# A bidirectional encoder layer on eight cores: the copies into Ucat on other engines, and four buffers in the GLU stage

**Trace summary.** The page is one execution under the profiler, slowest core; times in us unless marked ns, Lnnn a source line. Parts: engine busy times, 40 slices in busy tenths (PEclk is TensorE's granted clock), DMA queues, the critical chain, the costliest instruction groups (busy, mean ns, idle before and its releaser), DMA issues.

```text
span 6204.0 us, 54561 instructions; the slowest of 8 cores (6172.9 to 6204.0 us)
## 1 busy us (share of the span) xinstructions
PE 3280.7 (53%) x15340; PEld 1698.9 (27%) x15340; DVE 2066.3 (33%) x3825; ACT 1596.8 (26%) x2973; POOL 385.1 (6%) x515
## 2 busy tenths in 40 slices
PE   7357756324266566610143312555033288888889
PEld 7323323112133233300122211333011133333334
DVE  0034434213145445414244475232033322222222
ACT  0043324212132232301133312443033122222222
POOL 1100010010000000004422200000000000000000
PEclk9998877667555555555566655656565699999999
DMA  7652234331400210000110000000200433333332
GB/s 173 82 150 82 86 98 132 70 85 41 118 9 9 65 51 9 9 12 7 51 31 28 21 0 6 16 17 16 87 10 14 147 102 104 105 105 109 105 108 90
DMA packets 229575, 397.60 MB, mean 64 GB/s; under 512 B 75904, under 2 KB 131744, under 8 KB 226720
## 3 DMA queue, kind: packets, MB, share of 16 engines
q1 hardware_dynamic: 161792, 322.93, 16.3%
q0 software_dynamic: 67488, 71.19, 6.7%
HBM read 343.38 MB, written 82.94 MB: 69 GB/s over the span
## 4 chain that ended last, share of the span: by engine, by line
PE 42%; DMA 18%; DVE 16%; ACT 10%; issue 10%; POOL 2%; SPq 2%; DVEq 1%; ACTq 0%; POOLq 0%
PE ps_h L1366 9%; DMA Us<-ud 6%; PE ps_mm L1382 5%; PE ps_s L622 3%; PE ps_acc L674 3%; DMA w1b<-w 3%; DVE rden L690 3%; PE ps_g L968 3%; PE pj_ps L502 3%; PE pj_ps L450 2%; PE ps_bc L687 2%; PE ps_y L1134 2%; PE ps_y L1148 2%; DMA udD<-Us 2%; DMA w3b<-w 2%
## 5 line engine op out<-in xcount | busy, mean ns | idle before, releaser
L1366 PE MATMUL ps_h<-h2T,w 128*128 128x512 bf16 x2816 | 639.5, 390 | 46.2 <-ACT silu L1370 43.9
L1366 PEld LDWEIGHTS ps_h<-h2T,w 128*128 128x128 bf16 x2816 | 279.9, 100 | 401.6 <-issue 94.7
L428 PE MATMUL tp_ps<-ident_b,xn 128*128 128x128 bf16 x1152 | 128.0, 251 | 491.9 <-DVE hT L432 315.0
L626 ACT ACTIVATE pT<-ps_s 128x512 bf16<-128x512 f32 (+2 forms) x416 | 224.6, 564 | 610.1 <-PE ps_s L622 583.0
L622 PE MATMUL ps_s<-qT_all,kT_all 64*128 64x128 bf16 (+1 forms) x1184 | 283.9, 383 | 166.3 <-DMA qT_all<-qT_s 166.3
L959 PE MATMUL ps_tr<-ident_b,XE 128*128 128x128 bf16 x512 | 81.2, 286 | 432.4 <-DVE XE L923 328.2
L630 DVE TENSOR_TENSOR pTm<-pT,maskT 128x512 bf16<-128x512 bf16 (+2 forms) x416 | 159.3, 400 | 449.4 <-ACT pT L626 286.4
L1372 DVE TENSOR_TENSOR actT<-ps_h,silu 128x512 bf16<-128x512 f32 x176 | 121.7, 691 | 561.6 <-PE ps_h L1366 429.8
L1382 PE MATMUL ps_mm<-w_b,actT 128*128 128x512 bf16 x1408 | 305.2, 379 | 0.0
L1108 PE MATMUL ps_T<-YT,Xpb 64*128 64x512 bf16 x256 | 60.8, 621 | 438.9 <-DVE YT L923 308.6
L437 ACT ACTIVATE hT<-tp_ps,modc,sc 128x512 bf16<-128x512 bf16 x192 | 144.0, 776 | 456.6 <-PE tp_ps L428 455.7
(11 more groups left out here) (238 smaller groups left out, 5182.1 us busy)
## 6 DMA issues: line engine op xcount, KB each, us to landing
xt<-xoth SPq DMA_DIRECT2D x24, 2048.0 KB, 8.5
w<-w1b SPq DMA_DIRECT2D x176, 256.0 KB, 2.9
w<-w3b SPq DMA_DIRECT2D x176, 256.0 KB, 2.7
wada<-w_ada SPq DMA_DIRECT2D x8, 3072.0 KB, 13.6
xt<-xext SPq DMA_DIRECT2D x12, 2048.0 KB, 13.3
Us<-ud POOLq DMA_DIRECT2D x128, 128.0 KB, 2.9
Uraw<-Us SPq DMA_DIRECT2D x64, 256.0 KB, 2.7
xp<-xext SPq DMA_DIRECT2D x8, 2048.0 KB, 7.7
```

The lines of the kernel that those rows point to most:

```text
L428: S.op("tensor", lambda e, b=b, st=st, fc=fc, tb=tb: e.transpose(out=tp_ps[tb][:, st * 128:(st + 1) * 128], in_=xn[b][:, st, fc * 128:(fc ...
L626: S.op("scalar", lambda e, sp=sp, pt=pt, width=width: e.activation(out=pt[:, 0:width], in_=sp[:, 0:width], func=AF.Exp, scale=0.125), read ...
L1366: S.op("tensor", lambda e, hpp=hpp, wb=wb, wi=wi, kc=kc: e.matmul(out=hpp[:], lhsT=wb[:, wi, kc, :], rhs=h2T[:, kc, :], start=(kc == 0), s ...
```

**Old kernel.**

- time, median of 2 runs: 6213.44 us (6209.43 to 6217.44)
- profiled execution, its own time: 6205.57 us
- profiled execution, span of the slowest core: 6204.0 us (cores 6172.9 to 6204.0)
- mean granted TensorE clock: 0.702
- busy: TensorE, VectorE, ScalarE, GpSimd: 53%, 33%, 26%, 6%
- stage with Ucat: first GpSimd copy, last TensorE product: begin at 3011.6 and 3609.4 us
- there: GpSimd copies to Ucat: 64 of 128x1024, 1998 ns each (median)
- last GLU store, start: 4822.3 us

**Computes.**

```python
def _s5_bidirectional(u, ...):              # u: (B, S, 512), 32 groups of 16 channels
    ug = u.reshape(b, s_len, N_SSM_GROUPS, SSM_GROUP)
    y_f = _s5_direction(ug, ..., reverse=False)   # a linear recurrence over the tokens,
    y_b = _s5_direction(ug, ..., reverse=True)    # 64 complex states a group
    y = (y_f + y_b).reshape(b, s_len, SSM_WIDTH) + d_skip * u
    g = jax.nn.gelu(y)
    return g * jax.nn.sigmoid(g @ w_glu + b_glu)

def _encode(x, c, ...):
    h = _rmsnorm(x, norm1_g) * (1.0 + sc1) + sh1
    q, k, v, u = split(h @ w_in)
    attn = _dilated_attention(rope(q), rope(k), v)
    ssm = _s5_bidirectional(u, ...)
    mixed = concatenate([_rmsnorm(attn, attn_norm_g), _rmsnorm(ssm, ssm_norm_g)]) @ w_o
    x = x + g1 * mixed
    h = _rmsnorm(x, norm2_g) * (1.0 + sc2) + sh2
    x = x + g2 * ((silu(h @ w1) * (h @ w3)) @ w2)
    return _rmsnorm(x, final_g)
```

**Change tried.** The copies into Ucat leave GpSimd. Those of segments 0 and 2 go to VectorE, those of segments 1 and 3 to ScalarE, there in two halves. In the GLU stage y2, sg, sq and the PSUM tiles z_ps get four buffers in place of two, and the loops over the four column groups are split, so that each kind of operation is done for all four groups before the next kind. The operations and their sizes are the same in the GLU stage.

```diff
@@ -942,9 +942,16 @@
                                 out=Ucr[:, sg_, :, :], in_=Us.ap()[sg_, 2 * qq:2 * qq + 2].rearrange("g p n -> p g n")),
                                 reads=["Us"], writes=["Uraw0"])
                         for sg_ in range(4):
-                            S.op("gpsimd", lambda e, ub=ub, sg_=sg_: e.tensor_copy(
-                                out=Ucat[ub][:, sg_, :, :].rearrange("p g (m n) -> p g m n", m=8),
-                                in_=Ucr[:, sg_, :, :].rearrange("p g (n m) -> p g m n", m=8)), reads=["Uraw0"], writes=[f"Ucat{ub}"])
+                            if sg_ % 2 == 0:
+                                S.op("vector", lambda e, ub=ub, sg_=sg_: e.tensor_copy(
+                                    out=Ucat[ub][:, sg_, :, :].rearrange("p g (m n) -> p g m n", m=8),
+                                    in_=Ucr[:, sg_, :, :].rearrange("p g (n m) -> p g m n", m=8)), reads=["Uraw0"], writes=[f"Ucat{ub}"])
+                            else:
+                                for g2_ in range(2):
+                                    S.op("scalar", lambda e, ub=ub, sg_=sg_, g2_=g2_: e.activation(
+                                        out=Ucat[ub][:, sg_, g2_, :].rearrange("p (m n) -> p m n", m=8),
+                                        in_=Ucr[:, sg_, g2_, :].rearrange("p (n m) -> p m n", m=8), func=AF.Copy),
+                                        reads=["Uraw0"], writes=[f"Ucat{ub}"])
                         for dr in range(2):
                             q = dr * 16 + qq
                             xb = q % 2 if False else dr
@@ -1168,15 +1175,15 @@
                 udd = sbd("udD", [128, 4, 8, 512], BF16)
                 yall = sbd("yall", [128, 4, 8, 512])
                 wglu_b = sbd("wglu_b", [128, 4, 512], BF16)
-                y2 = [sbd(f"y2{i}", [128, 8, 64]) for i in range(2)]
+                y2 = [sbd(f"y2{i}", [128, 8, 64]) for i in range(4)]
                 g32 = [sbd(f"g32{i}", [128, 4, 512]) for i in range(2)]
                 gb = [sbd(f"gb{i}", [128, 4, 512], BF16) for i in range(2)]
-                sg = [sbd(f"sg{i}", [128, 512]) for i in range(2)]
+                sg = [sbd(f"sg{i}", [128, 512]) for i in range(4)]
                 o32 = [sbd(f"o32{i}", [128, 4, 512]) for i in range(2)]
-                sq = [sbd(f"sq{i}", [128, 512]) for i in range(2)]
+                sq = [sbd(f"sq{i}", [128, 512]) for i in range(4)]
                 rs = [sbd(f"rs{i}", [128, 512]) for i in range(2)]
                 sn = [sbd(f"sn{i}", [128, 4, 512], BF16) for i in range(2)]
-                z_ps = [psd(f"ps_z{i}", [128, 512]) for i in range(2)]
+                z_ps = [psd(f"ps_z{i}", [128, 512]) for i in range(4)]
                 ss_ps = [psd(f"ps_ss{i}", [128, 512]) for i in range(2)]
                 S.dma("gpsimd", lambda e: e.dma_start(out=wglu_b[:], in_=w_glu.ap().rearrange("(kc p) n -> p kc n", p=128)),
                       writes=["wglu_b"])
@@ -1194,34 +1201,39 @@
                     nsl = slice(tt * 64, tt * 64 + 64)
                     if part == 1:
                         for cc in range(4):
-                            yb = yn % 2; yn += 1
-                            S.op("vector", lambda e, yb=yb, cc=cc, nsl=nsl: e.scalar_tensor_tensor(
-                                out=y2[yb][:], in0=udd[:, cc, :, nsl], scalar=cols[:, C_DS + cc:C_DS + cc + 1], in1=yall[:, cc, :, nsl],
-                                op0=ALU.mult, op1=ALU.add), reads=["udD", f"yall{cc}", "cols"], writes=[f"y2{yb}"])
-                            S.op("scalar", lambda e, yb=yb, cc=cc, b=b: e.activation(
-                                out=g32[b][:, cc, :].rearrange("p (n s) -> p s n", s=8), in_=y2[yb][:], func=AF.Gelu_apprx_tanh),
-                                reads=[f"y2{yb}"], writes=[f"g32{b}_{cc}"])
+                            S.op("vector", lambda e, cc=cc, nsl=nsl: e.scalar_tensor_tensor(
+                                out=y2[cc][:], in0=udd[:, cc, :, nsl], scalar=cols[:, C_DS + cc:C_DS + cc + 1], in1=yall[:, cc, :, nsl],
+                                op0=ALU.mult, op1=ALU.add), reads=["udD", f"yall{cc}", "cols"], writes=[f"y2{cc}"])
+                        for cc in range(4):
+                            S.op("scalar", lambda e, cc=cc, b=b: e.activation(
+                                out=g32[b][:, cc, :].rearrange("p (n s) -> p s n", s=8), in_=y2[cc][:], func=AF.Gelu_apprx_tanh),
+                                reads=[f"y2{cc}"], writes=[f"g32{b}_{cc}"])
+                        for cc in range(4):
                             S.op("vector", lambda e, cc=cc, b=b: e.tensor_copy(out=gb[b][:, cc, :], in_=g32[b][:, cc, :]),
                                  reads=[f"g32{b}_{cc}"], writes=[f"gb{b}_{cc}"])
                         return
                     sp = ss_ps[b]; spk = f"ps_ss{b}"
                     for jc in range(4):
-                        zp = z_ps[jc % 2]; zpk = f"ps_z{jc % 2}"
+                        zp = z_ps[jc]; zpk = f"ps_z{jc}"
                         for kc in range(4):
                             S.op("tensor", lambda e, zp=zp, kc=kc, jc=jc, b=b: e.matmul(
                                 out=zp[:], lhsT=wglu_b[:, kc, jc * 128:(jc + 1) * 128], rhs=gb[b][:, kc, :],
                                 start=(kc == 0), stop=(kc == 3)), reads=["wglu_b", f"gb{b}_{kc}"], writes=[zpk])
-                        S.op("scalar", lambda e, zp=zp, jc=jc: e.activation(
-                            out=sg[jc % 2][:], in_=zp[:], func=AF.Sigmoid, bias=cols[:, C_BG + jc:C_BG + jc + 1]),
-                            reads=[zpk, "cols"], writes=[f"sg{jc % 2}"])
+                    for jc in range(4):
+                        S.op("scalar", lambda e, jc=jc: e.activation(
+                            out=sg[jc][:], in_=z_ps[jc][:], func=AF.Sigmoid, bias=cols[:, C_BG + jc:C_BG + jc + 1]),
+                            reads=[f"ps_z{jc}", "cols"], writes=[f"sg{jc}"])
+                    for jc in range(4):
                         S.op("vector", lambda e, jc=jc, b=b: e.tensor_tensor(
-                            out=o32[b][:, jc, :], in0=g32[b][:, jc, :], in1=sg[jc % 2][:], op=ALU.mult),
-                            reads=[f"g32{b}_{jc}", f"sg{jc % 2}"], writes=[f"o32{b}_{jc}"])
-                        S.op("scalar", lambda e, jc=jc, b=b: e.activation(out=sq[jc % 2][:], in_=o32[b][:, jc, :], func=AF.Square),
-                             reads=[f"o32{b}_{jc}"], writes=[f"sq{jc % 2}"])
-                        S.op("tensor", lambda e, sp=sp, jc=jc: e.matmul(out=sp[:], lhsT=ones_f[:], rhs=sq[jc % 2][:],
+                            out=o32[b][:, jc, :], in0=g32[b][:, jc, :], in1=sg[jc][:], op=ALU.mult),
+                            reads=[f"g32{b}_{jc}", f"sg{jc}"], writes=[f"o32{b}_{jc}"])
+                    for jc in range(4):
+                        S.op("scalar", lambda e, jc=jc, b=b: e.activation(out=sq[jc][:], in_=o32[b][:, jc, :], func=AF.Square),
+                             reads=[f"o32{b}_{jc}"], writes=[f"sq{jc}"])
+                    for jc in range(4):
+                        S.op("tensor", lambda e, sp=sp, jc=jc: e.matmul(out=sp[:], lhsT=ones_f[:], rhs=sq[jc][:],
                                                                        start=(jc == 0), stop=(jc == 3)),
-                             reads=["ones_f", f"sq{jc % 2}"], writes=[spk])
+                             reads=["ones_f", f"sq{jc}"], writes=[spk])
                     S.op("vector", lambda e, sp=sp, b=b: e.tensor_scalar(out=rs[b][:], in0=sp[:], scalar1=1.0 / 512, scalar2=EPS,
                                                                          op0=ALU.mult, op1=ALU.add), reads=[spk], writes=[f"rs{b}"])
                     S.op("scalar", lambda e, b=b: e.activation(out=rs[b][:], in_=rs[b][:], func=AF.Sqrt),
```

**Forecast.** It took engines waiting for one another in turn, none full, as the bound in both touched stages. From 6213 us it took 107 for the GLU stage and added 2 for the Ucat stage: 6108 us, range 6070 to 6150.

**Outcome.** The kernel now needs 1.8% less time.

The changed kernel takes 6113.68 us (median of 11 executions) against 6216.14 us (median of 10) for the kernel before, measured together. The ratio is 0.9818, with a 95% interval of 0.9792 to 0.9845: 1.8% faster, 96 to 129 us; whether the gain is over or under 2% is not decided. The profiled execution has a span of 6115.7 us on its slowest core. A few executions of every kernel were disturbed and lie far above the rest; ratios leave them out, and the experiments are read by their profiled execution and their stages.

The account below looks back on a forecast made before the run.

Parts of the forecast that it names:

- gain of 107 us in the GLU stage: GLU stage: overlapping the serial links saves 3.8 + 9.6 = 13.4 us a tile, about 107 us over eight tiles.
- loss of 2 us in the Ucat stage: Ucat stage: sixteen rounds give back some 6 us, the start costs about 8 us; called a draw.
- the four buffers: GLU stage: with four buffers the serial links of a 512-token tile overlap, saving 13.4 us a tile.
- the 22.5 us of one tile: GLU tile's second part, sigmoid to next z group four times over: 22.5 us before, falling to 12.9 us.
- 12.9 forecast: GLU tile's second part after: 1.28 us, four sigmoids of 0.70, one square of 0.63, four double passes of 2.05.
- an extra of up to 30 us: Denser GLU stage could lift the granted clock from 0.53 and shorten float32 passes, for up to 30 us more.
- three pieces: Ucat stage: 4.3 us of stalls a round removed, 3.9 us of copies before the next rotation, about 8 us at the start.
- The stalls that it removes: Ucat stage: about three VectorE rotations meeting GpSimd copies, 1.78 us against 0.35, lengthen each round by 4.3 us.
- The later start of the rotations: Ucat stage's start: first rotations can no longer run while GpSimd builds its table, costing about 8 us.
- the ScalarE copies were priced at 0.6 us each: Ucat stage: four ScalarE copies at about 0.6 us and one VectorE copy at 1.2 make 3.9 us before the next rotation.

**Why the forecast of the sum was right and two of its terms were not.**

The forecast was 6108 us, and 6114 was measured. That closeness is luck: the forecast had a gain of 107 us in the GLU stage and a loss of 2 us in the Ucat stage, and the runs show 136 us and 35 us. A gain that was 29 us too small and a loss that was 33 us too small cancelled.

The main cause of the gain is the order of operations in TensorE's queue in the GLU stage, which was worth 94 of its 136 us, and not the buffers. Before, the four z products of a column group stood behind the sum of squares of the group before, which waited for sigmoid, product and square in turn; so one group's work never overlapped the next one's. With the z products of a tile issued first, and nothing else changed but two more z tiles, the GLU stage fell from 342.5 to 248.6 us. With four buffers everywhere and the old order it stayed at 343.2 us. (The new order with two z tiles was not tried, so how much of the 94 us needs the four tiles is open.) The whole reordering brings 206.2 us. The other 42 us come with splitting the remaining loops and their four buffers; most of them are the gelu part, which went from 9.6 to 5.2 us a tile (4.4 us, times eight 35 us) and kept its 9.6 us where the buffers alone were doubled. Here the forecast was right that the z products of a tile are ready and that the links of the four groups overlap, but it gave the reason as the four buffers, and by themselves those brought nothing.

The term came out 29 us too small, for two reasons of about equal size (the figures are those of the slowest core of each profile). It took the 22.5 us of one tile for all of them, and that was the quickest of the eight: this part of a tile, from the sigmoids' table load to the last sum of squares, took 24.1 us on the mean of the eight (29.7 in the last tile), which makes 13 us. And after the change it took 11.0 us on the mean, not the 12.9 forecast, which makes 15 us more, because three of the forecast's sizes were too large (the gelus, in the part before, add a few us). The forecast added up four sigmoids of 0.70 us and four gelus of 1.13 us; back to back four sigmoids take 2.42 us and four gelus 3.90, since each starts before the last one has ended. It charged the sum of squares as four pairs of 2.05 us, the duration of a pair that stands alone. Eight passes in a row took 5.30 us in the quickest tile, and 6.68 and 6.27 in its neighbours: in the quickest one the weight loads are at first 0.86 us apart, at the granted clock of 0.50 (1.2 GHz), so that eight would take 6.9 us, and 0.43 us apart later in the tile, where a window of the trace shows 0.94 (2.4 GHz for nearly all of it). The lone pair of 2.05 us has 0.34 us of start and end that a row of eight pays once. The forecast named the clock as an extra of up to 30 us but kept it out of its sum; over the whole GLU stage the granted clock was 0.59 before and 0.67 after (median of the cores). By the Trainium skill, "ScalarE: Activation LUTs", section "What ACT_TABLE_LOAD costs", back-to-back activations overlap by about 93 ns. The trace agrees roughly: four sigmoids of 0.69 us in 2.42 us means starts 0.58 us apart, an overlap of 0.11 us.

The Ucat term, a loss of 2 us where 35 were measured, failed at the price of the ScalarE copies and at their effect on the rest of the stage. Two of its three pieces were about right. The stalls that it removes were put at 4.3 us a round: before, TensorE idled 15.9 us between its groups of 32 products (into ps_g) at the turn of a round and about 11.6 us within one, 4.3 us more. The later start of the rotations was put at 8 us and is 7.3, though the wait within the first round, 17.9 us before and 11.6 after, gives 6.2 us of it back, which the forecast did not have. But the ScalarE copies were priced at 0.6 us each from contiguous activations of the same width, and they read every eighth bf16 element and take 1.10 us. With that, the block between an eviction and the next rotation is 5.85 us instead of 3.9, which is more than the 4.3 us that it replaces: TensorE's wait at the turn of a round went from 15.9 to 17.2 us, 20 us in fifteen turns. On top of it the ps_g products got slower, 175.0 us against 160.7 in sum, at a lower granted clock in many of the groups; the forecast had nothing for these 14 us.

What turns this block from a draw into a loss is the scheduler's name. The six copies of a round go to different parts of Ucat but share one name, so that they alternate between two engines. With a name for each segment the four ScalarE copies still hold the next rotation for 4.48 us, about as much as the 4.3 us of stalls before; the other 1.37 us of the 5.85 are the VectorE copy between them and the hops. (A cheaper copy would have done as well: at the 0.6 us of the forecast the block would come to 3.9 us in spite of the shared name, an estimate.) Giving each segment its own name took the stage from 789.2 to 755.9 us, and so removed 33 of the 35 us. About 19 us of it are shorter waits at the turn of a round, 1.5 us the start, and 12.7 us shorter product groups. Why the clock is granted so differently is not settled: in the changed kernel groups of 4.5 us and of 5.9 us and more come in irregular turns without a change in the work, after waits that hardly differ (17.0 to 17.4 us at the turn of a round), while with the separate names nearly all take 4.7 to 5.4 us.

That a GpSimd copy holds a VectorE rotation was read from the trace of the kernel before, 1.78 us against 0.35, and the trace after has no rotation on line 917 over 0.353 us, where before the longest took 2.109 us. With the copies back on GpSimd and the rest of the change kept, the longest took 2.08 us again. The Trainium skill, "SBUF — State Buffer", section "Who interferes with whom", states that a VectorE instruction with two SBUF inputs contends with a GpSimd instruction that reads SBUF, and calls the port pair that they share an exclusive lock. The trace agrees: the rotation of 1.78 us started at 3090.41, inside a GpSimd copy of 1.99 us that had begun at 3090.05, and ended 0.15 us after it.

With the GLU part alone and the copies left on GpSimd the kernel took 6073.93 us in its profiled execution, and its ratio to the kernel before was 0.9802 (0.9709 to 0.9895); its Ucat stage was back at 754.8 us, its GLU stage at 205.2. The Ucat part alone cost 33 us, a ratio of 1.0054 (1.0006 to 1.0102). So the two effects add up, and the move of the copies gave away 35 us of what the new order had gained.

**What to carry to other kernels.**

Read TensorE's queue as a queue: when a short product that waits for a long chain stands before work that is ready, more buffers change nothing and a different order changes much; here moving sixteen products ahead, with two more z tiles, was worth 94 us and doubling the buffers alone 0. When work moves from an idle engine to two busy ones, price it by a row of the same access pattern, and look for names in the scheduler that tie independent parts together. Take a repeated part by its mean over all repeats and not by one of them: 22.5 us for 24.1 cost 13 us here. And check the terms of a forecast one by one even when the total fits, since two errors of 30 us can hide each other.

**What the runs showed of the hardware.**

- A ScalarE copy of 128x512 bf16 that reads at a step of 16 bytes takes 1.10 us, while a ScalarE square of 128x512 float32 in order takes 0.63. VectorE copies twice the elements at the same step in 1.06 us. That is 2.15 ns an element on ScalarE against 1.2 without the step, and 1.04 ns on VectorE, whose copy of 512 bf16 elements from PSUM in order takes 0.42 us or 0.83 ns each. The step costs ScalarE far more. The type does not explain it: in the kernel before, a ScalarE square of 128x512 that reads bf16 in order (L1305) took 0.63 us, while two operations that write float32 at a step of 32 bytes, the gelu (L1201) and the copy of ps_y (L1152), took 1.12 and 1.09. No run changed the step alone. The Trainium skill, "SBUF — State Buffer", section "Door 1: The DMA port swizzle", says in a note that an access that crosses into a new 16-byte line pays a penalty; the ScalarE rows agree with that, and the VectorE rows show little of it.
- The function-table load took 1.28 us each time; there are 23 in the GLU stage, before and after alike. The regrouping did not reduce their number, because gelu, sigmoid and square root already came in three blocks a tile.
